# Layer norms with row sums taken from the additions and squares on ScalarE

**Trace summary.** One profiled execution on the slowest core, in us unless ns is written; L12 is line 12 of the kernel. 1 busy time (PEld: TensorE's weight loads), 2 busy tenths in 40 slices (PEclk: granted clock), 3 DMA queues, 4 the chain that ended last, 5 costly groups with the idle time before them and its releaser, 6 DMA issues. The chain is left out here.

```text
span 2311.6 us, 31137 instructions
## 1 busy us (share of the span) xinstructions
PE 2216.6 (96%) x12117; PEld 1999.6 (87%) x12117; DVE 941.6 (41%) x1579; ACT 452.4 (20%) x799; POOL 513.3 (22%) x253
## 2 busy tenths in 40 slices
PE   5999999999999989999898899899999999999996
PEld 5999999999999879997677458799999999999995
DVE  3344343443434570002133545633443434434347
ACT  3111112111111221111123540211111111111111
POOL 3212212122122131212121422222112121121213
PEclk8999999999999999999797699999999999999998
DMA  7110111101101021110103011010101101011011
GB/s 255 38 54 27 54 43 38 54 27 54 53 29 55 29 77 49 43 36 22 58 19 132 5 75 49 19 55 28 54 27 54 54 27 54 27 54 49 33 55 77
DMA packets 37801, 118.39 MB, mean 51 GB/s; under 512 B 5863, under 2 KB 10599, under 8 KB 37487
## 3 DMA queue, kind: packets, MB, share of 16 engines
q1 hardware_dynamic: 37743, 117.58, 14.2%
HBM read 106.29 MB, written 11.27 MB: 51 GB/s over the span
## 5 line engine op out<-in xcount | busy, mean ns | idle before, releaser
L110 PE MATMUL bank<-x_hi,f_w_hi 128*128 128x362 f32 (+1 forms) x2112 | 694.1, 329 | 32.2 <-DVE f_h_full L481 15.0
L112 PE MATMUL bank<-x_hi,f_w_low 128*128 128x362 f32 (+1 forms) x2112 | 694.0, 329 | 0.0
L352 POOL TENSOR_TENSOR f_w_low<-f_w_raw,f_w_hi 128x1024 fp32r<-128x1024 f32 x132 | 316.6, 2414 | 1197.8 <-ACT f_w_hi L279 1197.8
L501 DVE TENSOR_TENSOR acc<-bank,acc 128x512 f32<-128x512 f32 x756 | 500.2, 689 | 14.1 <-PE bank L414 5.8
L110 PEld LDWEIGHTS bank<-x_hi,f_w_hi 128*128 128x128 f32 x2112 | 399.6, 189 | 35.3 <-issue 16.8
L481 DVE TENSOR_TENSOR f_h_full<-bank,f_silu 128x362 f32<-128x362 f32 (+1 forms) x132 | 70.7, 536 | 831.8 <-PE bank L112 828.0
L112 PEld LDWEIGHTS bank<-x_hi,f_w_low 128*128 128x128 f32 x2112 | 399.7, 189 | 0.0
L111 PE MATMUL bank<-x_low,f_w_hi 128*128 128x362 f32 (+1 forms) x1056 | 347.2, 329 | 0.0
L111 PE MATMUL bank<-x_lo,f_w_hi 128*128 128x362 f32 (+1 forms) x1056 | 346.1, 328 | 0.0
L413 PE MATMUL bank<-f_w_hi,f_h_lo 128*128 128x512 f32 x720 | 281.7, 391 | 0.0
L414 PE MATMUL bank<-f_w_low,f_h_hi 128*128 128x512 f32 x720 | 281.6, 391 | 0.0
(11 more groups left out here) (156 smaller groups left out, 2184.2 us busy)
## 6 DMA issues: line engine op xcount, KB each, us to landing
f_w_raw<-ffn_in SPq DMA_DIRECT2D x132, 512.0 KB, 4.3
rp_w_raw<-w_ret_in SPq DMA_DIRECT2D x16, 512.0 KB, 3.5
acc<-x_rows_in SPq DMA_DIRECT2D x1, 4096.0 KB, 13.7
kept_rows<-acc SPq DMA_DIRECT2D x8, 512.0 KB, 2.7
ow_raw<-w_out_in SPq DMA_DIRECT2D x8, 512.0 KB, 11.2
y_out<-acc SPq DMA_DIRECT2D x8, 512.0 KB, 2.6
n_rows<-ln_rows_in SPq DMA_DIRECT2D x6, 512.0 KB, 7.7
gp_stage<-w_att_in SPq DMA_DIRECT2D x6, 512.0 KB, 3.5
```

The lines of the kernel that those rows point to most:

```text
L110: pe.matmul(out, wh, xh, start=first, stop=False)
L112: return pe.matmul(out, wl, xh, start=False, stop=last)
L352: pool.tensor_tensor(flat(w_lo[s][j]), flat(w_raw[s][j]), flat(w_hi[s][j]).bitcast(F32), ALU.subtract).then_inc(done, 1)
L501: dve.tensor_tensor(acc[r, t, d], down_ps[(n + 2 * s) % 4][r, :], acc[r, t, d], ALU.add).then_inc(down_free, 1)
```

**Old kernel.**

- time, median of 3 runs: 2312.28 us (2310.28 to 2313.9)
- profiled execution, its own time: 2313.4 us
- its span: 2311.6 us
- TensorE busy: 2216.6 us, 96%
- VectorE busy: 941.6 us, 41%
- ScalarE busy: 452.4 us, 20%
- GpSimd busy: 513.3 us, 22%
- mean granted TensorE clock: 0.965

**Computes.**

```python
def _layer_norm(x, g, b):
    mu = jnp.mean(x, axis=-1, keepdims=True)
    var = jnp.mean(jnp.square(x - mu), axis=-1, keepdims=True)
    return (x - mu) * lax.rsqrt(var + LN_EPS) * g + b

def _decoder_layer(x, ...):       # x: 1024 + 64 tokens of 1024 features, D_FF = 2816
    x = _layer_norm(DN_ALPHA * x + 0.5 * _swiglu(x, f1g, f1u, f1d), ln_g[0], ln_b[0])
    m, ... = _mixer(x, w_in, w_out, ...)          # retention and windowed attention, side by side
    x = _layer_norm(DN_ALPHA * x + m, ln_g[1], ln_b[1])
    x = _layer_norm(DN_ALPHA * x + 0.5 * _swiglu(x, f2g, f2u, f2d), ln_g[2], ln_b[2])
```

**Modification.** The two additions of a tile write their row sums too (`accum_out`), and one small VectorE instruction makes the negative mean of them. ScalarE squares the centred row with a sum into a scratch tile, centres the tile in place, and takes the root. GpSimd's gain stays. VectorE's shift multiplies by the inverse deviation in the same instruction; it and the inversion of tile t-1 now stand behind the mean of tile t. The last tile is centred and gained on VectorE. The low half of tile t-3 is taken in the turn of tile t, behind its additions and mean (before, `low` of t-2 at the end of tile t in the output projection, and ahead of the next tile's additions in the FFN). The load of one projection weight waits for the last squares, whose scratch it overlaps. TensorE's program is not changed.

```diff
         def add_last(t):
-            for n in (2 * t, 2 * t + 1):
-                add_part(A, 0, n)
+            r = rows_of(t)
+            for half in range(2):
+                n, d = 2 * t + half, slice(512 * half, 512 * half + 512)
+                dve.wait_ge(down_done, DOWNS * A + n + 1)
+                dve.wait_ge(down_free, DOWNS * A + n + 1)
+                dve.scalar_tensor_tensor(acc[r, t, d], down_ps[n % 4][r, :], 1.0, acc[r, t, d], ALU.mult, ALU.add,
+                                         accum_out=norm.row_sum(t, half)).then_inc(down_free, 1)
...
         def norm_tile(t):
             add_last(t)
-            norm.statistics(dve, t, added(t))
+            norm.mean(dve, t, added(t))
+            if 3 <= t < TOKEN_TILES - 1:
+                norm.low(dve, t - 3)
             if t:
+                norm.invert(dve, t - 1)
                 norm.shift(dve, t - 1)
-            norm.invert(dve, t)
-            norm.centre(dve, t)
...
         norm_tile(2)
-        norm.low(dve, 0)
         norm_tile(3)
-        norm.low(dve, 1)
         norm_tile(4)
         h_and_split(B, 1, 2)
-        norm.low(dve, 2)
-        norm_tile(5)
-        norm.low(dve, 3)
-        norm_tile(6)
-        norm.low(dve, 4)
-        norm_tile(7)
-        norm_tile(8)
-        norm.gain(dve, 8)
-        norm.shift(dve, 8)
+        for t in range(5, TOKEN_TILES):
+            norm_tile(t)
+        norm.invert(dve, TOKEN_TILES - 1)
+        norm.centre_and_gain(dve, TOKEN_TILES - 1)
+        norm.shift(dve, TOKEN_TILES - 1)
         for t in range(5, TOKEN_TILES):
             norm.low(dve, t)
...
+    def mean(self, dve, t, summed):
         r = self.part(t)
+        dve.wait_ge(*summed)
+        dve.tensor_scalar(self.stats[r, t, 2:3], self.row_sum(t, 0), self.row_sum(t, 1), -1.0 / D_MODEL,
+                          ALU.add, ALU.mult).then_inc(self.averaged, 1)
 
     def deviation(self, act, t):
         r = self.part(t)
-        act.wait_ge(self.aggregated, t + 1)
-        act.activation(self.stats[r, t, 14:15], self.stats[r, t, 13:14], ACT.Sqrt,
-                       bias=self.eps[r, 0:1]).then_inc(self.deviated, 1)
+        act.wait_ge(self.averaged, t + 1)
+        act.activation(self.squares[r, :], self.tile(t), ACT.Square, bias=self.stats[r, t, 2:3],
+                       accum_out=self.stats[r, t, 3:4]).then_inc(self.squared, 1)
+        act.wait_ge(self.squared, t + 1)
+        if t < BLOCKS:
+            act.activation(self.tile(t), self.tile(t), ACT.Identity, bias=self.stats[r, t, 2:3]).then_inc(self.centred, 1)
+        act.activation(self.stats[r, t, 4:5], self.stats[r, t, 3:4], ACT.Sqrt, bias=self.eps[r, 0:1],
+                       scale=1.0 / D_MODEL).then_inc(self.deviated, 1)
...
+    def centre_and_gain(self, dve, t):
+        r = self.part(t)
+        dve.wait_ge(self.rows_loaded, 32)
+        dve.wait_ge(self.squared, t + 1)
+        dve.scalar_tensor_tensor(self.tile(t), self.tile(t), self.stats[r, t, 2:3], self.rows[r, 0, :],
+                                 ALU.add, ALU.mult).then_inc(self.gained, 1)
...
+    def shift(self, dve, t):
         r = self.part(t)
         dve.wait_ge(self.inverted, t + 1)
...
         dve.wait_ge(self.gained, t + 1)
-        dve.tensor_tensor(self.tile(t), self.tile(t), self.rows[self.part(t), 1, :], ALU.add).then_inc(self.affine, 1)
+        dve.scalar_tensor_tensor(self.tile(t), self.tile(t), self.stats[r, t, 5:6], self.rows[r, 1, :],
+                                 ALU.mult, ALU.add).then_inc(self.affine, 1)
...
     def sync_second(sp):
         sp.wait_ge(*room)
-        for j in (V, GATE):
-            sp.dma_start(w_raw[j][:, :], w_in[j]).then_inc(staged[j], 16)
+        sp.dma_start(w_raw[V][:, :], w_in[V]).then_inc(staged[V], 16)
+        sp.wait_ge(norm.squared, TOKEN_TILES)
+        sp.dma_start(w_raw[GATE][:, :], w_in[GATE]).then_inc(staged[GATE], 16)
...
                 dve.scalar_tensor_tensor(acc[r, t, d], acc[r, t, d], ALPHA, ps[n % BANKS][r, :],
-                                         ALU.mult, ALU.add).then_inc(proj_free, 1)
-            norm.statistics(dve, t, (proj_free, BANKS + 2 * t + 2))
+                                         ALU.mult, ALU.add, accum_out=norm.row_sum(t, half)).then_inc(proj_free, 1)
+            norm.mean(dve, t, (proj_free, BANKS + 2 * t + 2))
+            if t >= 3:
+                norm.low(dve, t - 3)
             if t:
+                norm.invert(dve, t - 1)
                 norm.shift(dve, t - 1)
-            norm.invert(dve, t)
-            norm.centre(dve, t)
-            if t >= 2:
-                norm.low(dve, t - 2)
-        norm.gain(dve, TOKEN_TILES - 1)
+        norm.low(dve, TOKEN_TILES - 3)
+        norm.invert(dve, TOKEN_TILES - 1)
+        norm.centre_and_gain(dve, TOKEN_TILES - 1)
         norm.shift(dve, TOKEN_TILES - 1)
```

More of the change, by code:

```diff
@@ L571, with __init__ @@
 class Norm:
-    def __init__(self, core, tag, eps, acc, rows, stats, ident, turn_ps, xh=None, xl=None, keep=None,
+    def __init__(self, core, tag, eps, acc, rows, stats, squares, ident, turn_ps, xh=None, xl=None, keep=None,
                  rescale=None, y_out=None):
         self.eps, self.acc, self.rows, self.stats, self.ident = eps, acc, rows, stats, ident
+        self.squares = squares
         self.turn_ps, self.xh, self.xl = turn_ps, xh, xl
@@ L579, in __init__ @@
         sem = lambda n: core.semaphore(tag + n)
-        self.rows_loaded, self.counted, self.aggregated, self.deviated, self.inverted = map(
-            sem, ("rows_loaded", "counted", "aggregated", "deviated", "inverted"))
+        self.rows_loaded, self.averaged, self.squared, self.deviated, self.inverted = map(
+            sem, ("rows_loaded", "averaged", "squared", "deviated", "inverted"))
         self.centred, self.gained, self.affine = map(sem, ("centred", "gained", "affine"))
@@ L600, in load_rows, with row_sum, gain @@
         sp.dma_start(self.rows[:, 1, :], src[1]).then_inc(self.rows_loaded, 16)
-    def statistics(self, dve, t, ready):
+    def row_sum(self, t, half):
+        return self.stats[self.part(t), t, half:half + 1]
+    def mean(self, dve, t, summed):
         r = self.part(t)
[L605 to L609, removed]
+        dve.wait_ge(*summed)
+        dve.tensor_scalar(self.stats[r, t, 2:3], self.row_sum(t, 0), self.row_sum(t, 1), -1.0 / D_MODEL,
+                          ALU.add, ALU.mult).then_inc(self.averaged, 1)
     def deviation(self, act, t):
         r = self.part(t)
-        act.wait_ge(self.aggregated, t + 1)
-        act.activation(self.stats[r, t, 14:15], self.stats[r, t, 13:14], ACT.Sqrt,
-                       bias=self.eps[r, 0:1]).then_inc(self.deviated, 1)
+        act.wait_ge(self.averaged, t + 1)
[6 more added lines that the diff above has]
+                       scale=1.0 / D_MODEL).then_inc(self.deviated, 1)
+    def gain(self, pool, t):
+        pool.wait_ge(self.rows_loaded, 32)
+        pool.wait_ge(self.centred, t + 1)
+        pool.tensor_tensor(self.tile(t), self.tile(t), self.rows[:, 0, :], ALU.mult).then_inc(self.gained, 1)
+    def centre_and_gain(self, dve, t):
[4 more added lines that the diff above has]
+                                 ALU.add, ALU.mult).then_inc(self.gained, 1)
     def invert(self, dve, t):
@@ L619, in invert @@
         dve.wait_ge(self.deviated, t + 1)
-        dve.reciprocal(self.stats[r, t, 15:16], self.stats[r, t, 14:15]).then_inc(self.inverted, 1)
-    def centre(self, dve, t):
+        dve.reciprocal(self.stats[r, t, 5:6], self.stats[r, t, 4:5]).then_inc(self.inverted, 1)
+    def shift(self, dve, t):
         r = self.part(t)
         dve.wait_ge(self.inverted, t + 1)
[L625 to L633, removed]
         dve.wait_ge(self.gained, t + 1)
-        dve.tensor_tensor(self.tile(t), self.tile(t), self.rows[self.part(t), 1, :], ALU.add).then_inc(self.affine, 1)
+        dve.scalar_tensor_tensor(self.tile(t), self.tile(t), self.stats[r, t, 5:6], self.rows[r, 1, :],
+                                 ALU.mult, ALU.add).then_inc(self.affine, 1)
     def turn(self, pe, t):
@@ L1831, in decoder_layer @@
     ffn1_buffers = FfnBuffers("f1_", weights, weights, weights)
+    squares1 = weights.put("n1_squares", [P, D_MODEL])
     m = Layout(nc, max(slots_at, weights.at))
     rows1 = m.put("n1_rows", [P, 2, D_MODEL])
-    stats1 = m.put("n1_stats", [P, TOKEN_TILES, 16])
+    stats1 = m.put("n1_stats", [P, TOKEN_TILES, 6])
     first_at = m.at
@@ L1839, in decoder_layer @@
     rows2 = even.put("n2_rows", [P, 2, D_MODEL])
-    stats2 = even.put("n2_stats", [P, TOKEN_TILES, 16])
-    stats3 = even.put("n3_stats", [P, TOKEN_TILES, 16])
+    stats2 = even.put("n2_stats", [P, TOKEN_TILES, 6])
+    stats3 = even.put("n3_stats", [P, TOKEN_TILES, 6])
+    squares2 = Layout(nc, out_weights.end).put("n2_squares", [P, D_MODEL])
     odd = Layout(nc, x_at)
@@ L1849, in decoder_layer @@
     load = load_stage(core, i["x"], i["x_rows"], i["small"], small, ones_head, eps, eps_twice, acc, xh, x_raw, xl)
```

(6 more changed lines are left out.)

**After the run.** Change in run time: +0.63%.

The changed kernel takes 2326.8 us (median; 2324.26 to 2334.32), beside 2311.28 us for the kernel before measured with it. The ratio is 1.0063, interval 1.0051 to 1.0076: slower by 0.63%, some 14.6 us on a time before of 2312.28 us.

A forecast was written before the change was run, and what follows sets the result against it. The prediction took TensorE (96% busy) to bound the kernel, so VectorE counts only where TensorE waits or at the end. Middle norm 12, first norm -2.5 and last norm -5 gave +4.5 us: 2317 us, range 2308 to 2326.

The forecast's parts named there:

- The output projection's term: Middle norm, in the output projection: turns 1 to 5 each wait 2.4 us for the low half, 12 us lost in all.
- The sixth wait hides: Middle norm, end of the output projection: turn 6 hides in the 6.4 us gap before the next stage.
- Norm 1: First norm: VectorE's queue end shortens, but turns 1, 3 and 4 each wait about 2.4 us; net 2.5 us off.
- the price of a function table: Around ScalarE's squares: function tables reloaded at 1.28 us each, named as an added risk upward.
- The tail: Last norm, at the kernel's end: less VectorE work per tile and an earlier hidden-layer split take 5 us off.
- The loop: Last norm: mean to gained some 4.8 us; the loop through shift and next adds gives about 3.7 us per tile.
- the split of the hidden layer: Ahead of the last norm: comes earlier, having taken 1.58 us beside GpSimd; counted within the 5 us off the end.

**Why the direction was right and the size three times too small.**

**The main cause, foreseen.** TensorE's turn of tile t-2 waits for the low half of tile t-3. The change put that low half behind the additions of tile t, which wait for the very matmuls that TensorE has just issued ahead of the turn. So each tile of the output projection ends in a wait of addition 0.69, accumulator read 0.08, mean 0.21 and low half 1.21, measured 2.3 us (13.7 us in six). With only this order, in the output projection, undone the kernel took 2310.39 us in place of 2326.8; with only this order made in the old kernel it took 2343.41 us, where the kernel before took 2313.36 in the same series. The forecast had 2.4 us for each of five waits, 12 us, and the mechanism and the size of a single wait were right.

**The output projection's term was too small.** It lost 15.2 us, from 106.0 to 121.2, not 12. The forecast counted the waits and not what TensorE does after one: after two of the five waits its granted clock fell to 1.2 GHz for some 3.5 us, and the stretch took 16.0 or 16.1 us in place of 14.6. These two falls cost 2.9 us and the five waits 11.4; the last 0.9 us stays open (a stretch with a wait of 2.3 us grew by 2.5). In the old kernel with the late low half, where a wait is 3.5 us, the clock fell after all five.

**"The sixth wait hides" failed.** The forecast let the wait of the sixth turn vanish in the 6.4 us gap before FFN 2. But that gap is no fixed slack: it is the chain turn, ScalarE's copy of the high half, ScalarE's rounding of the first FFN weights, GpSimd's split of them, first matmul. The timeline of ScalarE after the change shows it in that order:

```profile
1499.64 1.02 ACT L670 ACTIVATE x_hi<-bank 128x1024 fp32r<-128x1024 f32 x1 [1.12 <-PE bank L659]
1500.69 2.00 ACT L279 ACTIVATE f_w_hi<-f_w_raw 128x1024 fp32r<-128x1024 f32 x2
```

Before, the copy began 2.6 us after the last addition began (1481.31 to 1483.91), held by the root of the last tile; now 3.7 us (1495.98 to 1499.64), held by the turn, which had waited for the low half. From the start of GpSimd's split to the first matmul it was 3.0 us and not 2.4 (1501.82 to 1504.82, before 1486.10 to 1488.55). So the gap shrank only from 6.4 to 5.2 us against a wait of 2.4, and this stretch took 1.6 us more, 1.1 for the copy and 0.6 for the split; in the old kernel with 3.5 us waits, where the copy began 5.6 us behind the addition, it took 4.1 us more.

**Norm 1: forecast 2.5 us gained, measured 3.2 us lost.** The forecast gave no full working for its 2.5: three waits of 2.4 us in place of 11.0 would save 3.8. TensorE waited 11.0 us in three waits before (2.03, 2.02, 6.99) and 11.3 us in four after (3.74, 2.26, 2.27, 3.03). The waits were thus not shortened, and the loss itself is the clock's, which the forecast put at nothing. From the first turn to the seventh the same 218 matmuls kept TensorE busy 3.5 us longer. After the change the clock fell behind three of its waits (stretches from turn to turn at 0.87, 0.77 and 0.86), before behind one while it worked (0.86). Windows before, then after (stretch, its length, TensorE busy, granted clock, DMA share, GB/s):

```profile
798.63:850.59 51.96, 39.80 (x218) 0.94 0.25 93
797.89:853.49 55.60, 43.34 (x218) 0.91 0.25 90
```

The waits of 2.26 and 2.27 us are the order's, as forecast. Undone here too, and not only in the output projection, it made norm 1 2.6 us shorter (97.4 and not 100.0), with TensorE busy for 41.0 us at a clock of 0.93, although the waits still summed to 11.0 (3.76, 3.75, 3.50). Two steps on the waits were missed. First, the wait of the turn of tile 1 became 3.74 us, because ScalarE gets to the high half late. The forecast knew the price of a function table, 1.28 us, but not where it would stand. Timeline of ScalarE after the change:

```profile
799.07 1.15 ACT L617 ACTIVATE n_squares<-acc,n_stats 128x1024 f32<-128x1024 f32 x1 [2.57 <-DVE n_stats L611]
800.13 0.19 ACT L617 ACTIVATION_READ_ACCUMULATOR n_squares<-acc,n_stats 128x1 f32 x1
800.35 1.15 ACT L621 ACTIVATE acc<-acc,n_stats 128x1024 f32<-128x1024 f32 x1
801.52 1.28 ACT L622 ACT_TABLE_LOAD   x1
802.82 0.29 ACT L622 ACTIVATE n_stats<-n_stats,small 128x1 f32<-128x1 f32 x1
803.02 1.00 ACT L670 ACTIVATE x_hi<-bank 128x1024 fp32r<-128x1024 f32 x1
```

Before, the root was ScalarE's first work for a tile, and its table came while ScalarE idled (loaded at 797.26, root at 801.20 after 2.65 us of waiting). Squares and centring run in whatever table is there, so the load now comes behind them, inside the chain. This is read from the timeline; no run took the load away. Second, the wait of 6.99 us for tile 5's low half fell only to 3.03, not away. The gate weight, held back until the last squares were done, kept ScalarE from the high half behind it (ScalarE, then VectorE):

```profile
849.75 1.06 ACT L776 ACTIVATE rp_w_hi<-rp_w_raw 128x1024 fp32r<-128x1024 f32 x1 [3.03 <-DMA rp_w_raw<-w_ret_in]
850.72 0.46 ACT L796 ACTIVATE ret_q<-bank 128x362 f32<-128x362 f32 x1
851.07 1.02 ACT L670 ACTIVATE x_hi<-bank 128x1024 fp32r<-128x1024 f32 x1
...
847.82 3.23 DVE L646 SCALAR_TENSOR_TENSOR acc<-acc,n_stats,n_rows 64x1024 f32<-64x1024 f32 x1
852.12 1.23 DVE L677 TENSOR_TENSOR x_low<-bank,x_hi 128x1024 fp32r<-128x1024 f32 x1 [1.07 <-ACT x_hi L670]
```

But VectorE was busy with the last tile's shift until 851.05 and idle only 1.07 us for that high half, so at most 1.1 of the 3.03 us is the gate weight's; the rest lay in VectorE's own queue. With the order undone in both places VectorE did not wait for this high half at all, and TensorE's wait was still 3.50 us.

**The tail: forecast 5 us gained, some 3.2 measured.** The loop was foreseen, its pace was not. VectorE's start of a tile in norm 3 was 4.8 us behind the last; after the change the additions of tiles 6, 7 and 8 begin 5.0 and 4.0 us apart. Timeline of VectorE:

```profile
2304.51 0.68 DVE L514 SCALAR_TENSOR_TENSOR acc<-bank,acc 128x512 f32<-128x512 f32 x1
...
2308.33 1.28 DVE L646 SCALAR_TENSOR_TENSOR acc<-acc,n_stats,n_rows 128x1024 f32<-128x1024 f32 x1 [0.86 <-POOL acc L628]
2309.54 0.68 DVE L514 SCALAR_TENSOR_TENSOR acc<-bank,acc 128x512 f32<-128x512 f32 x1
...
2312.22 1.28 DVE L646 SCALAR_TENSOR_TENSOR acc<-acc,n_stats,n_rows 128x1024 f32<-128x1024 f32 x1 [1.06 <-POOL acc L628]
2313.54 0.69 DVE L514 SCALAR_TENSOR_TENSOR acc<-bank,acc 64x512 f32<-64x512 f32 x1
```

VectorE's own work is about 3 us a tile, but the shift waits for GpSimd's gain (2.40 us), behind squares (1.15) and centring (1.15). The loop over three engines sets the pace, as forecast, but at 4.0 us a tile at best and not the forecast 3.7, and 1.28 us of table load stands in it once, before the root of tile 5 at 2305.68, which delayed the squares of tile 6. From the second addition of tile 5 to the end it took 21.3 us and not 24.9. Ahead of that, from VectorE's last `f_h_full` of FFN 2 to that addition, it took 6.3 us and not 5.9: the split of the hidden layer ran in 0.54 us and not 1.58, as forecast, but the granted clock was 0.73 and not 1.00. In both runs with the output projection's order back it stayed at 1.00 and this piece took 4.8 us, so there the tail gained 4.7. The whole stretch of FFN 2 and norm 3 shrank by 4.3 us (807.5 to 803.2), which comes near the forecast partly because 1.1 us of it were gained ahead of the tail.

**The sum.** Forecast: 12 - 2.5 - 5 = 4.5 us. Profiled pair: output projection 15.2, start of FFN 2 1.6, norm 1 3.2, FFN 2 and norm 3 -4.3, together 15.7 us; the untouched mixer (-3.1) and the start (-0.7) bring the pair to its 11.9. The medians say 14.6 by the ratio and 15.5 by their difference. The forecast of 2317 us, range 2308 to 2326, was on the right side, and the time of 2326.8 us lies just above its top; slower by over 0.2% had been given a chance of 0.48, no more. The error is in the terms: 3.2 and 1.6 us too little in the middle, 5.7 us in norm 1, 0.7 us in the last. Some 2.9, 3.5 and 1.5 us in the first, the third and the last of these are TensorE's clock behind its waits, for which the forecast had no term.

**What to carry to other kernels.**

Before moving an instruction on a helping engine, name what TensorE waits for it, and check that the instruction does not come to stand behind one that is itself released by TensorE's latest matmuls: that makes a round trip per tile, whatever is saved elsewhere. With the low halves where they were the same change ran at 0.998 of the time before, so the place of one instruction per tile decided its sign; the gain that is left is small, and lies at the kernel's end. A wait of a few us also costs what TensorE's clock loses behind it. And a gap ahead of the next stage is slack only if its chain does not begin with what is being delayed.

**What the runs showed of the hardware.**

- In the output projection waits of only 2.3 us lowered TensorE's granted clock after two of five, at 1.4 to 1.5 us each, and waits of 3.5 us after five of five, at 1.6 to 1.8 us each (17.2 to 17.4 us in place of 15.6): a wait of 2.3 us made its stretch longer by 2.5 to 4.0 us.
- `accum_out` is nearly free on VectorE: the addition of 128x512 stayed at 0.69 us, and the accumulator read is 0.08 us. On ScalarE the squares of 128x1024, from SBUF with a bias from SBUF, took 1.15 us, a plain copy from PSUM 1.03, and the read 0.19 us.
- The squares and the centring needed no table load, the root behind them did, 1.28 us. The Trainium skill, "ScalarE: Activation LUTs", section "What ACT_TABLE_LOAD costs", has about 1283 ns for the load, and the trace agrees.
- The 64-row centring with gain on VectorE took 1.27 us at the end of the kernel, where GpSimd was idle, and 3.17 us at 1502.63, while GpSimd split weights (timeline of VectorE after the change):

```profile
1502.63 3.17 DVE L634 SCALAR_TENSOR_TENSOR acc<-acc,n_stats,n_rows 64x1024 f32<-64x1024 f32 x1
...
2317.54 1.27 DVE L634 SCALAR_TENSOR_TENSOR acc<-acc,n_stats,n_rows 64x1024 f32<-64x1024 f32 x1
```

The Trainium skill, "GPSIMD Engine Reference", section "Specifications", says that GpSimd shares its SBUF interface with VectorE and contends with instructions that have two SBUF inputs. This one has two, and the trace agrees. VectorE's rescaling of 128x1024 rows with one input in SBUF was slower too: 2.79 us at 1518.27 beside a split, 0.68 us at 1498.10 without one.
